# Paged sample attention: three slots of keys in four-page tiles, loads written out, values behind the next batch's first quad

## What was changed

A third slot: `keys` becomes twelve tiles of four pages, `quad[j][n]`, nine of their own and three (quads 0 to 2 of slot 2) in the area at `free_y`, which holds the outputs of later stages and is idle here but for `sc`; `kr` grows to three slots. Batch b goes into slot b % 3 and waits for the outputs of batch b-3. The hardware loops of SP and POOL are written out as 8 batches. The lists `LOADED` are dealt anew, and ACT issues its three pages of the next batch singly, behind quads 1, 2 and 3. `load_batch` is split into `load_page`, which issues the same two transfers.

On TensorE the scores of quad 3 and the spread of the maxima of batch b-1 now stand ahead of quad 0 of batch b; the probabilities and outputs of b-1 follow that quad directly; then come quad 1, scores 0, the row sums of b-1, quads 2 and 3. On ScalarE the exponential of b-1 stands ahead of the copies of quad 0, and the copy of the probabilities behind them. `probabilities` waits for one rope copy less of the next batch, and the wait for `pt_taken` moves from quad 2 to quad 1. VectorE's program is unchanged. Hunks that only rename slots and tiles are left out:

```diff
-    GP, GC, NQ = 4, 4 * PAGE, NPG // 4
+    GP, GC, NQ, NSLOT = 4, 4 * PAGE, NPG // 4, 3
...
-    LOADED = (0, 2, 5, 8, 10, 13, 15), (1, 4, 6, 9, 12, 14), (3, 7, 11)
+    LOADED = (0, 2, 4, 6, 9, 12, 14), (1, 3, 5, 8, 10, 13), (7, 11, 15)
...
-        keys = k.sb(ctx, "ms_keys", [P, 2, NPG, KVL])
+        quad = [[k.sb(ctx, f"ms_keys{j}{n}", [P, GP, KVL]) if (j, n) not in ((2, 0), (2, 1), (2, 2)) else
+                 k.at(free_y, f"ms_keys{j}{n}", [P, GP, KVL], words=2 * (GC + R) + n * GP * KVL)
+                 for n in range(NQ)] for j in range(NSLOT)]
...
-            load(0, 0)
-            load(1, 1)
-            with eng.Fori(1, NB // 2) as i:
-                for j in range(2):
-
-                    eng.wait_ge(S["o_made"], 2 * i + j - 1)
-                    load(2 * i + j, j)
+            for b in range(NB):
+                if b >= NSLOT:
+                    eng.wait_ge(S["o_made"], b - NSLOT + 1)
+                for n in LOADED[e]:
+                    load_page(eng, e, b, b % NSLOT, n)
...
-                    if b and n == 2:
+                    if b and n == 1:
                         pe.wait_ge(S["pt_taken"], b)
...
-                    pe.wait_ge(S["tr_taken"], NQ * b + 6 if b < NB - 1 else NQ * NB)
+                    pe.wait_ge(S["tr_taken"], NQ * b + 5 if b < NB - 1 else NQ * NB)
                     pe.wait_ge(S["e_done"], 2 * (b + 1))
...
                 for b in range(NB):
+                    if b:
+                        scores(b - 1, NQ - 1)
+                        spread_maxima(b - 1)
                     transposes(b, 0)
                     rope_keys(b, 0)
                     if b:
-                        scores(b - 1, NQ - 1)
+                        probabilities(b - 1)
+                        outputs(b - 1)
+                    else:
+                        pe.wait_ge(S["qd"], GP)
                     transposes(b, 1)
                     rope_keys(b, 1)
-                    if b:
-                        spread_maxima(b - 1)
-                    else:
-                        pe.wait_ge(S["qd"], GP)
                     scores(b, 0)
                     if b:
-                        probabilities(b - 1)
-                        outputs(b - 1)
-                    transposes(b, 2)
-                    rope_keys(b, 2)
-                    scores(b, 1)
-                    if b:
                         turn_outputs(b - 1)
-                    transposes(b, 3)
-                    rope_keys(b, 3)
-                    scores(b, 2)
+                    for n in range(2, NQ):
+                        transposes(b, n)
+                        rope_keys(b, n)
+                        scores(b, n - 1)
...
-                load_batch(act, 2, 1, 1)
+                for n in LOADED[2]:
+                    load_page(act, 2, 1, 1, n)
                 act.wait_ge(S["nsc"], 1)
                 for b in range(NB):
-                    for n in range(NQ):
-                        if b and n == 2:
-                            exponential(b - 1)
-                            copy_probabilities(b - 1)
+                    if b:
+                        exponential(b - 1)
+                    copy_keys(b, 0)
+                    copy_rope(b, 0)
+                    if b:
+                        copy_probabilities(b - 1)
+                    for n in range(1, NQ):
                         copy_keys(b, n)
                         copy_rope(b, n)
-                        if n == 2 and 1 <= b < NB - 1:
-                            act.wait_ge(S["o_made"], b)
-                            load_batch(act, 2, b + 1, (b + 1) % 2)
+                        if 1 <= b < NB - 1:
+                            if n == 1 and b + 1 >= NSLOT:
+                                act.wait_ge(S["o_made"], b + 2 - NSLOT)
+                            load_page(act, 2, b + 1, (b + 1) % NSLOT, LOADED[2][n - 1])
```

More of the change, by code:

```diff
@@ L906, in mla_sample_stage @@
         "pn_made", "pn_taken", "pt_made", "pt_taken", "o_made", "o_taken", "ot_made", "r_done", "ot_taken", "uv_made")}
-    LOADED = (0, 2, 5, 8, 10, 13, 15), (1, 4, 6, 9, 12, 14), (3, 7, 11)
-    k_in = [[[k.sem(f"ms_k{e}{j}{g}") for g in range(NQ)] for j in range(2)] for e in "spa"]
+    LOADED = (0, 2, 4, 6, 9, 12, 14), (1, 3, 5, 8, 10, 13), (7, 11, 15)
+    k_in = [[[k.sem(f"ms_k{e}{j}{g}") for g in range(NQ)] for j in range(NSLOT)] for e in "spa"]
     loads = [[2 * sum(n in mine for n in range(GP * g, GP * (g + 1))) for g in range(NQ)] for mine in LOADED]
@@ L924, in mla_sample_stage @@
         pages = k.sb(ctx, "ms_pages", [1, NB * NPG], I32)
-        keys = k.sb(ctx, "ms_keys", [P, 2, NPG, KVL])
-        kr = k.sb(ctx, "ms_kr", [P, 2, NPG, ROPE])
+        quad = [[k.sb(ctx, f"ms_keys{j}{n}", [P, GP, KVL]) if (j, n) not in ((2, 0), (2, 1), (2, 2)) else
+                 k.at(free_y, f"ms_keys{j}{n}", [P, GP, KVL], words=2 * (GC + R) + n * GP * KVL)
+                 for n in range(NQ)] for j in range(NSLOT)]
+        kr = k.sb(ctx, "ms_kr", [P, NSLOT, NPG, ROPE])
         kr0 = k.sb(ctx, "ms_kr0", [ROPE, TS])
@@ L947, in mla_sample_stage, with load_page @@
         query = lambda kk, b: qabs[:, kk, b, :, :].rearrange("p h t -> p (h t)")
[L949 to L955, removed]
+        def load_page(eng, e, b, j, n):
+            page = eng.value_load(pages[0:1, bass.ds(b * NPG + n, 1)], min_val=0, max_val=io["lat"].shape[0] - 1)
+            eng.dma_start(kr[:, j, n, :], io["kr"][bass.ds(page, 1)].rearrange("a p c -> p (a c)"))\
+               .then_inc(k_in[e][j][n // GP], 16)
+            eng.dma_start(quad[j][n // GP][:, n % GP, :], io["lat"][bass.ds(page, 1)].rearrange("a p c -> p (a c)"))\
+               .then_inc(k_in[e][j][n // GP], 16)
         def load_keys(eng, e):
             eng.wait_ge(S["pg"], 16)
-            def load(b, j):
-                load_batch(eng, e, b, j)
-            load(0, 0)
-            load(1, 1)
-            with eng.Fori(1, NB // 2) as i:
-                for j in range(2):
-                    eng.wait_ge(S["o_made"], 2 * i + j - 1)
-                    load(2 * i + j, j)
+            for b in range(NB):
[3 more added lines that the diff above has]
+                    load_page(eng, e, b, b % NSLOT, n)
         with nc.Block() as block:
@@ L1000, in transposes @@
                 def transposes(b, n):
-                    j, i = b % 2, NQ * b + n
+                    j, i = b % NSLOT, NQ * b + n
                     for e in range(3):
-                        pe.wait_ge(k_in[e][j][n], 16 * loads[e][n] * (b // 2 + 1))
+                        pe.wait_ge(k_in[e][j][n], 16 * loads[e][n] * (b // NSLOT + 1))
                     if i >= 2:
@@ L1009, in transposes @@
                             mm = pe.transpose(B[2 * (n % 2) + kk][:, g * PAGE:(g + 1) * PAGE],
-                                              keys[:, j, GP * n + g, kk * P:(kk + 1) * P], ident)
+                                              quad[j][n][:, g, kk * P:(kk + 1) * P], ident)
                         mm.then_inc(S["t_made"], 1)
@@ L1016, in rope_keys @@
                         pe.wait_ge(S["tr_taken"], i)
-                    if b and n == 2:
+                    if b and n == 1:
                         pe.wait_ge(S["pt_taken"], b)
                     pe.transpose(xb[:, n * P:(n + 1) * P],
-                                 kr[:, b % 2, GP * n:GP * (n + 1), :].rearrange("p a c -> p (a c)"), ident).then_inc(S["tr_made"], 1)
+                                 kr[:, b % NSLOT, GP * n:GP * (n + 1), :].rearrange("p a c -> p (a c)"), ident).then_inc(S["tr_made"], 1)
                 def scores(b, n):
@@ L1053, in outputs @@
                 def outputs(b):
-                    j = b % 2
+                    j = b % NSLOT
                     pe.wait_ge(S["pn_taken"], b + 1)
@@ L1059, in outputs @@
                             pe.matmul(o_ps[g * R:(g + 1) * R, :], pT[:, n * P + g * R:n * P + (g + 1) * R],
-                                      keys[:, j, GP * n + g, :], start=(n == 0), stop=False, skip_group_check=True)
+                                      quad[j][n][:, g, :], start=(n == 0), stop=False, skip_group_check=True)
                     pe.matmul(o_ps, pnT[:, :], new[:, :], start=False, stop=True, skip_group_check=True).then_inc(S["o_made"], 1)
@@ L1114, in _ @@
                 act.wait_ge(S["pg"], 16)
-                load_batch(act, 2, 0, 0)
+                for n in LOADED[2]:
+                    load_page(act, 2, 0, 0, n)
                 act.wait_ge(S["qd_zero"], 1)
```

## The computation

```
sc_past = einsum('bthc,bsc->bhts', q_abs, lat_past) + einsum('bthr,bsr->bhts', q_rope, kr_past)
sc = concatenate([sc_past * MLA_SCALE, sc_new], axis=-1)
pr = softmax(sc, axis=-1)
o_lat = einsum('bhts,bsc->bthc', pr[..., :P], lat_past) + einsum('bhts,bsc->bthc', pr[..., P:], lat_new)
```

## Baseline

| | |
|---|---|
| median of 3 executions | 2604.76 us (2602.73 to 2605.34) |
| profiled execution | 2603.54 us |
| its span, first to last instruction | 2601.9 us |
| mean PE clock of the span | 0.918 of full |
| the changed stage | 602.90 to 758.05 us from the span's start |

### Its profile

One profiled execution on the slowest core, in us unless ns is written; L12 is line 12 of the kernel. 1 busy time (PEld: TensorE's weight loads), 2 busy tenths in 40 slices (PEclk: granted clock), 3 DMA queues, 4 the chain that ended last, 5 costly groups with the idle time before them and its releaser, 6 DMA issues. The chain is left out here.

```text
span 2601.9 us, 51029 instructions
## 1 busy us (share of the span) xinstructions
PE 2280.0 (88%) x20442; PEld 2073.2 (80%) x20442; DVE 1317.5 (51%) x2428; ACT 649.8 (25%) x1340; POOL 285.6 (11%) x225
## 2 busy tenths in 40 slices
PE   5999589997763999977877899798999999999994
PEld 5999367776541899953776898798999999999994
DVE  5111644443547555535634224355666666666667
ACT  3000233443431444410223012112122222111212
POOL 2333000003313000000310310130000000000000
PEclk9999799998985999975898898899999999999997
DMA  3110100004520000010314124201111111111112
GB/s 131 49 45 27 37 11 11 11 1 112 145 60 0 8 4 4 4 40 0 123 41 131 71 73 148 79 33 55 49 48 43 49 50 49 50 41 50 33 33 73
DMA packets 79018, 131.55 MB, mean 51 GB/s; under 512 B 26705, under 2 KB 56274, under 8 KB 78706
## 3 DMA queue, kind: packets, MB, share of 16 engines
q1 hardware_dynamic: 67698, 117.12, 13.6%
q0 software_dynamic: 4224, 8.13, 1.2%
q10 hardware_dynamic: 6912, 3.54, 0.5%
HBM read 119.48 MB, written 9.29 MB: 49 GB/s over the span
## 5 line engine op out<-in xcount | busy, mean ns | idle before, releaser
L345 PE MATMUL psum<-high,ff_up 128*128 128x352 f32 x2112 | 517.5, 326 | 4.9 <-DVE ff_u L2439 3.1
L345 PEld LDWEIGHTS psum<-high,ff_up 128*128 128x128 f32 x2112 | 370.6, 189 | 7.1 <-DVE ff_u L2439 4.3
L345 PE MATMUL psum<-low,ff_up 128*128 128x352 f32 x1056 | 341.1, 323 | 0.0
L345 PE MATMUL psum<-hid,ff_down 128*128 128x352 f32 x1584 | 259.6, 325 | 12.1 <-issue 12.1
L345 PEld LDWEIGHTS psum<-hid,ff_down 128*128 128x128 f32 x1584 | 258.0, 189 | 12.4 <-issue 12.4
L345 PE MATMUL psum<-h_high,pj_part 128*128 128x352 f32 x960 | 236.0, 327 | 30.4 <-POOL pj_part L396 24.7
L345 PEld LDWEIGHTS psum<-low,ff_up 128*128 128x128 f32 x1056 | 199.5, 189 | 0.0
L345 PEld LDWEIGHTS psum<-h_high,pj_part 128*128 128x128 f32 x960 | 172.1, 192 | 31.1 <-POOL pj_part L396 24.7
L2484 DVE TENSOR_TENSOR x<-x,psum 128x352 f32<-128x352 f32 x264 | 137.2, 521 | 114.8 <-PE psum L345 114.8
L345 PE MATMUL psum<-h_low,pj_part 128*128 128x352 f32 x480 | 157.7, 328 | 0.0
L2334 ACT ACTIVATE ff_up<-ff_slot 128x1024 fp32r<-128x1024 f32 x44 | 46.2, 1051 | 390.9 <-PE psum L345 384.7
(11 more groups left out here) (395 smaller groups left out, 4605.2 us busy)
## 6 DMA issues: line engine op xcount, KB each, us to landing
ff_slot<-in_w_up SPq DMA_DIRECT2D x44, 512.0 KB, 3.3
ff_slot<-in_w_down SPq DMA_DIRECT2D x22, 512.0 KB, 3.2
pj_slot<-in_w_in SPq DMA_DIRECT2D x20, 512.0 KB, 3.2
mk_slot<-in_w_mkv SPq DMA_DIRECT2D x16, 512.0 KB, 3.3
mz_k<-in_memk SPq DMA_DIRECT2D x8, 1024.0 KB, 5.5
mz_v<-in_memv SPq DMA_DIRECT2D x8, 1024.0 KB, 7.5
ms_keys<-in_lat SPq DMA_DIRECT2D x56, 128.0 KB, 2.7
ms_keys<-in_lat POOLq DMA_DIRECT2D x48, 128.0 KB, 3.0
```

The source lines that it names most:

```text
L345: mm = pe.matmul(ps, w(a, kk), rhs(b, kk), start=(kk == 0 and n == 0), stop=(kk == nk - 1 and n == 2))
```

## Measured

The kernel needs nearly the same time, 0.43% more.

The kernel with the change takes 2609.35 us (median of 18 runs, 2605.10 to 2618.80) against 2601.31 for the one before (18 runs, 2592.19 to 2608.41). The ratio of the two on record is 1.0043 [1.0033, 1.0053] (the brackets hold its 95% interval), which is some 11 us; the two medians alone lie 8.0 us apart. The profiled execution of after, 2618.80 us, is the longest of its 18, so its stretches show the kind of loss and overstate its size.

What follows compares the result with a forecast made beforehand. A ring of dependences among VectorE, TensorE and ScalarE, without loads, was taken to bound the stage at 16.42 us a batch. Full-clock terms +5.38 and clock falls +9.6 gave +15.0 on 2604.76: 2619.7 us, range 2608 to 2630.

Steps and rivals of the forecast that it cites:

- the forecast's own range: Median time if the main forecast holds: 2613 to 2627 us, chance 0.62.
- full-clock rival: All terms right but TensorE's clock does not fall: 2610.2 us, chance 0.18.
- Slots: Key loads start a batch earlier; every load wait inside the batches goes, winning only what lies above 16.42 us a batch.
- 16.42 a batch: Sample attention before the change: serial dependences without loads, 10.36 + 6.06 us a batch.
- M(0): Start of batch 0's maximum on VectorE: 0.99 us sooner, with the last scores ahead of the next quad.
- M(7): Start of the last batch's maximum on VectorE: forecast at 746.38 us against 741.00, +5.38.
- Copies: ScalarE's two key copies and a rope copy of quad 0 between exponential and probabilities: 1.25 us more a batch.
- M to T: From a batch's maximum to its reciprocal on VectorE: 10.36 us becomes 11.61 at full clock.
- T to M: From reciprocal to next maximum on VectorE: 6.06 us in six batches, about 5.0 in the last.
- The sum at full clock: All terms of the sample attention stage without clock falls: +5.38 us, tail behind the last maximum unchanged.
- The clock: TensorE's clock falls in each of six batches with shifts: 6 x 1.6 = 9.6 us, between 0 and 19.
- The faster case: Quad 0's copies and batch 7's extra quad hidden, no load waits: 5.40 us sooner, 2599.4 us, chance 0.07.

Runs made afterwards that it cites:

- f6: e1 with 128 identity transposes added on TensorE, 16 ahead of each spread and 16 in the last batch; ratio to the kernel before 0.9979.
- e1: The change's three slots and written-out loads, with the kernel before's order on TensorE and ScalarE; ratio to the kernel before 1.0044.
- e3: The change with 182 identity transposes added on TensorE, 16 ahead of each spread and 10 ahead of the probabilities; ratio to the kernel before 1.0058.
- e4: The change with quad 0's transposes ahead of the spread and its copies ahead of the exponential; ratio to the kernel before 1.0077.
- f5: The change with 256 identity transposes on TensorE, ahead of spread and probabilities, at the start and in the last batch; ratio to the kernel before 1.0005.
- f7: e1 with the first of VectorE's two token shifts moved ahead of taking the outputs; ratio to the kernel before 0.9945.

## Afterwards

### Why the prediction was right, and where it was off

**Direction and range** held: slower by 0.43%, 2609.35 in 2608 to 2630. In microseconds the median lies under the forecast's own range (2613 to 2627) and beside the full-clock rival's 2610.2, in part because the kernel before came out at 2601.31 over 18 runs, not 2604.76. That it still lies in the range, 1.35 above its lower end, is in part luck. As ratios, the forecast was 1 + 15.0/2604.76 = 1.0058, the lower end of its own range 1.0032 and the rival 1.0021; the measured interval, 1.0033 to 1.0053, holds neither sum and lies inside the forecast's own range. The rival's mechanism did not happen either: the clock was 0.86. The forecast was too large, by the ratio 15.0 for some 11 us.

**Slots.** The key waits went as counted. The step counted this as a gain of what lies above 16.42 a batch and left it there. At a held clock the rows agree: f6 needs 112.94 from M(0) to M(7) against 116.29. Without it the step is wrong: e1 needs 120.89. The step lacked the question where TensorE's idle time goes once the key waits are gone. I asked it only of the new order; the old one answers it the same way.

**Key waits and the clock.** The clock also falls where no wait for keys stands: after has none behind M(0) and a clock of 0.86 from M(0) to M(7), e1 0.87; the kernel before, with its key waits, has 0.97 over the same stretch.

**M(0).** The gain of 0.99 did not come: M(0) stands 21.84 after the stage's start, 21.41 before. M(0) follows the copies' end by 1.28, as worked out (619.96 to 621.24), but those copies end 20.56 after the stage's start in place of 19.14, with a longer wait for the first keys (5.1 against 4.6). Kernels with the same loads have 19.83 (e3) and 21.84 (e4), so 0.99 is within what the start varies by, and the page lists are not shown to make it late.

**Copies.** They stand where the step said. M to T at full clock is 11.41, not 11.61: the copies cost 1.05, not 1.25. The probabilities start 1.19 behind the exponential in place of 0.15: the first copy starts 0.10 before the exponential's last row ends (704.49, 704.59), and the 0.15 that they lagged before, of which 0.06 is left behind the rope copy, was not taken off the 1.25. The last T to M is 4.98 for the 5.03 worked out, the pauses 2.35, 1.65 and 0.78 for 2.30, 1.7 and 0.78. ScalarE's loads cost nothing: T to M stays at 6.06.

**The sum at full clock** was +5.38. f5 gives it: its stage is 2.38 longer than before's, of which 3.26 was won by the filled last batch, so 2.38 + 3.26 = 5.6 without that. The errors of the terms cancel, which is luck: M(0) was to come 0.99 sooner and came 0.26 later in f5, and M to T settles 0.2 below what was worked out. The tail, taken as unchanged, is 13.69 in after for 14.85.

**The clock.** The step expected a fall in each of the six batches with shifts. Five of them lose time and batch 4 does not, and batch 0, for which the step took nothing, since it has no pause of 2.3 ahead of its spread, loses the most, 4.74. The losses are not equal either: M to T above 11.41 sums to 14.85 us in the profiled execution, the longest of 18, with single batches from 0.5 to 4.7; batches 1 to 6 make 10.1 of it. By the ratios, 1.0043 - 1.0005 = 0.38% is 9.9 us, of which the last batch is 2.1: 7.8 where I took 9.6 (the two intervals leave it uncertain by about 4 us). So the kind of loss was right, its place only in part.

**The faster case** needed the copies hidden. e4 hides them, and is slower still, at a clock of 0.82; at a held clock it was not run.

### What to carry to other kernels

A wait that is longest by name may only be spending idle time that another engine's ring sets anyway; work out that ring first, and ask in which pieces the idle time will come once the wait is gone. Where TensorE pauses in every turn of a loop, read the granted clock of that loop before and after, and price a fall from rows at both levels. Shortening the ring (here one shift moved by a few lines) made the buffer worth having: 0.9945 with it, 0.9991 without.

### What the runs showed that I had not expected

- More buffers alone made the kernel slower, 1.0044, with less idle time on TensorE, but gathered into one piece of 2.38 us in six batches, and a lower clock. Identity transposes in that piece and in the last batch, work that nobody needs, turned it into 0.9979.
- The same pauses did not always have the same effect: with 2.35, 1.65 and 0.78 in two neighbouring batches of after, one ran at full clock (11.41) and the other took 14.57. In f7 the clock fell around pauses of 0.32, 0.89 and 0.78 in one batch and not in the next.
- A few hundred more instructions on TensorE in one stage came with four pauses of 1.7 to 2.0 us in another loop, 1,200 us and more behind the stage (e3), and a different number of them with none (f5). The cause is not settled.
